# A build-time scheduler with other transfer times: B blocks of the second chunk ahead of the first chunk's convolutions

### What does this kernel compute?

```python
h = _rmsnorm(x, norm_mix_g)
a_val, a_gate, b_gate, c_gate, b_in = jnp.split(h @ w_in, ...)
u = a_val * jax.nn.sigmoid(a_gate)                    # group A
ua, nbuf_a = _causal_dwconv(u, buf_a, w_conv_a)       # width 31
ya = jax.nn.silu(_head_layernorm(ua + b_conv_a, gn_a_g, gn_a_b)) * beta_a
z = c_gate * b_in                                     # group B
zb, nbuf_b = _causal_dwconv(z, buf_b, w_conv_b)       # width 3
yb = b_gate * zb * beta_b
x = x + jnp.concatenate([ya, yb], axis=-1) @ w_out
h = _rmsnorm(x, norm_ffn_g)
upc, nbuf_f = _causal_dwconv(h @ w_up, buf_f, w_conv_f)
gate, val = jnp.split(upc, 2, axis=-1)
x = x + (jax.nn.silu(gate) * val) @ w_down
```

### What does the change do?

Three numbers and one term of the simulation are other ones: a DMA from GpSimd's queue begins to be served no earlier than 8,500 ns, the 16 copies of `spread(0)` land 13,500 ns later, and the added landing times of the fourth B weight and of chunk 2's tokens are 500 and 4,500 instead of 4,000 and 5,000 ns. The recorded operations are the same.

```diff
--- before.py
+++ after.py
@@ -156,7 +156,7 @@
             free[e] = t + c
             if o.dma is not None:
                 k = o.dma[:2] == "u4"
-                server[k] = max(server[k], t + c) + o.nbytes / self.DMA_RATE[k]
+                server[k] = max(server[k], t + c, 0.0 if e != "pool" else 8500.0) + o.nbytes / self.DMA_RATE[k]
                 o.end = server[k] + self.DMA_NS + o.lag
             else:
                 o.end = t + c
@@ -719,7 +719,7 @@
         for s in range(4):
             for q in range(4):
                 dma("sp", U[32 * s:32 * s + 32, q].rearrange("p c n -> p (c n)"), ubf[p][32 * q:32 * q + 32, 8 * s:8 * s + 4 * UW],
-                    reads=[f"ubh{p}"] + [f"ub{p}_{c}" for c in range(4)], writes=[f"{nm}_{s}{q}"], pool="u4", n=16, after=after)
+                    reads=[f"ubh{p}"] + [f"ub{p}_{c}" for c in range(4)], writes=[f"{nm}_{s}{q}"], pool="u4", n=16, after=after, lag=13500.0 if i == 0 else 0.0)
 
     def sample_u():
         p = (NCH - 1) % 2
@@ -887,8 +887,8 @@
         root(st1, t, t + 1, "st1")
         hn1(0, t)
         T1(0, t)
-    dma("pool", wB[3].rearrange("p k n -> p (k n)"), winb[3], writes=["wB3"], pool="wb", n=4, after=["wA0"], lag=4000.0)
-    load_xn(2, eng="pool", after=["wA0"], lag=5000.0)
+    dma("pool", wB[3].rearrange("p k n -> p (k n)"), winb[3], writes=["wB3"], pool="wb", n=4, after=["wA0"], lag=500.0)
+    load_xn(2, eng="pool", after=["wA0"], lag=4500.0)
     setup_rest()
     for t in range(3):
         sq1(1, t)
```

### What did one profiled run look like?

How to read it: one execution, slowest core, us unless ns; L and a number is a source line. 1 busy time by engine, 2 the same in 40 slices (tenths; PEclk the granted TensorE clock), 3 DMA queues, 4 the chain that set the end, 5 groups by cost and what they waited for, 6 DMA issues and landing times.

```text
span 801.3 us, 14995 instructions; the slowest of 8 cores (798.1 to 801.3 us)
## 1 busy us (share of the span) xinstructions
PE 763.6 (95%) x4895; PEld 398.6 (50%) x4952; DVE 561.4 (70%) x640; ACT 403.9 (50%) x642; POOL 214.6 (27%) x281
## 2 busy tenths in 40 slices
PE   5949999999999999999999999999999999999996
PEld 3636555555565644444445445445445444444443
DVE  5524878878786876789899999999999805223233
ACT  4315898496756576565645555555555403111112
POOL 7002210303321311354444434434434400000000
PEclk9988999999999999999999999999999999999998
DMA  8998755694796873131221221311311463532211
GB/s 190 166 245 160 163 131 180 140 260 78 213 171 202 145 185 130 34 59 32 43 48 31 50 41 30 59 32 30 57 30 29 108 159 103 213 106 106 80 75 58
DMA packets 39555, 87.50 MB, mean 109 GB/s; under 512 B 18579, under 2 KB 19091, under 8 KB 39334
## 3 DMA queue, kind: packets, MB, share of 16 engines
q1 hardware_dynamic: 31844, 57.43, 24.9%
q0 software_dynamic: 7488, 28.84, 21.2%
q10 hardware_dynamic: 146, 0.27, 0.1%
HBM read 80.90 MB, written 19.71 MB: 126 GB/s over the span
## 4 chain that ended last, share of the span: by engine, by line
PE 87%; DMA 3%; DVE 3%; issue 3%; ACT 2%; POOL 1%; SPq 0%; DVEq 0%; ACTq 0%; POOLq 0%
PE ps L1120 35%; PE ps L1328 19%; PE ps L691 15%; PE ps L855 8%; PE ps L742 4%; PE ps L1160 3%; DMA arena<-wina 2%; DVE arena L515 2%; DMA arena<-arena 1%; ACT arena L511 1%; PE ps L1352 1%; PE ps L658 1%; DVE arena L527 1%; PE ps L764 1%; PE ps L757 1%
## 5 line engine op out<-in xcount | busy, mean ns | idle before, releaser
L1120 PE MATMUL ps<-arena 128*128 128x512 bf16 x1375 | 304.8, 378 | 2.8 <-DVE arena L515 0.7
L511 ACT ACTIVATE arena<-arena 128x168 f32<-128x168 f32 (+8 forms) x224 | 155.7, 700 | 231.7 <-DVE arena L520 132.3
L515 DVE SCALAR_TENSOR_TENSOR arena<-ps,arena 128x1020 f32<-128x1020 f32 (+2 forms) x200 | 234.6, 1192 | 17.3 <-ACT arena L511 8.8
L515 DVE SCALAR_TENSOR_TENSOR arena<-arena 128x168 f32<-128x168 f32 (+11 forms) x217 | 186.9, 867 | 46.1 <-POOL arena L809 26.5
L1120 PEld LDWEIGHTS ps<-arena 128*128 128x128 bf16 x1408 | 135.5, 97 | 162.8 <-issue 1.6
L691 PE MATMUL ps<-arena 128*128 128x384 bf16 (+1 forms) x960 | 159.1, 324 | 2.1 <-DVE arena L524 1.0
L1328 PE MATMUL ps<-arena 128*128 128x512 bf16 x689 | 151.2, 379 | 0.8
L520 POOL TENSOR_TENSOR arena<-arena 128x1020 bf16<-128x1020 f32 (+2 forms) x88 | 118.1, 1343 | 112.4 <-DVE arena L515 86.1
L511 ACT ACTIVATE arena<-ps,arena 128x1020 f32<-128x1020 f32 (+2 forms) x112 | 109.5, 987 | 50.9 <-PE ps L1120 50.6
L520 DVE TENSOR_TENSOR arena<-ps,arena 128x512 f32<-128x512 f32 (+4 forms) x99 | 60.6, 617 | 100.6 <-PE ps L1328 81.8
L691 PEld LDWEIGHTS ps<-arena 128*128 128x128 bf16 x960 | 92.5, 99 | 60.5 <-issue 8.6
(11 more groups left out here) (45 smaller groups left out, 239.9 us busy)
## 6 DMA issues: line engine op xcount, KB each, us to landing
arena<-xp SPq DMA_DIRECT2D x26, 512.0 KB, 6.4
arena<-wup POOLq DMA_DIRECT2D x22, 512.0 KB, 6.3
arena<-arena SPq DMA_DIRECT2D x96, 104.0 KB, 4.2
x2d<-arena SPq DMA_DIRECT2D x17, 512.0 KB, 4.5
arena<-x2d SPq DMA_DIRECT2D x17, 512.0 KB, 6.9
yp<-arena SPq DMA_DIRECT2D x15, 512.0 KB, 2.6
arena<-wdn POOLq DMA_DIRECT2D x11, 512.0 KB, 6.2
arena<-xp POOLq DMA_DIRECT2D x6, 512.0 KB, 24.4
```

The lines of the kernel that those rows point to most:

```text
L511: P.add("act", lambda e: e.activation(out=out, in_=in_, func=func, **kw), reads=reads, writes=writes, after=after, c=c - 60.0, table=TABLE ...
L515: P.add("dve", lambda e: e.scalar_tensor_tensor(out=out, in0=in0, scalar=scalar, in1=in1, op0=op0, op1=op1), reads=reads, writes=writes, c ...
L1120: ins = e.matmul(ps[:, b, :], lhsT=wv[:, k, 128 * gv:128 * gv + 128], rhs=h2T[:, k, c0:c0 + 512], start=(k == 0), stop=(k == 7))
```

### How long did it take before?

| what | value |
|---|---|
| time, median of 3 runs | 801.7 us (801.24 to 803.47) |
| profiled execution, its own time / its span on the slowest core | 802.8 us / 801.3 us |
| TensorE matmuls (PE) busy | 763.6 us, 95% |
| VectorE (DVE) busy | 561.4 us, 70% |
| ScalarE (ACT) busy | 403.9 us, 50% |
| GpSimd (POOL) busy | 214.6 us, 27% |
| the chain that ended last, by engine | PE 87%, DMA 3%, DVE 3%, issue 3%, ACT 2% |

### What was expected?

TensorE was taken as bound by its queue's order: 9 to 11 us of waiting filled and 2 us of slow matmuls gone, 12 at best, less 3 given back, leaves 9 us saved: 793 us, range 787 to 800.

### Did it help?

Run time stayed within half a per cent, down by 0.32%.

The changed kernel takes 799.99 us (median of 20 runs), the kernel before 802.6 us beside it: ratio 0.9968, 95% interval 0.9958 to 0.9978, so 2.6 us less. Ratios here leave out executions in which one die ran at a lower clock. The profiled execution took 799.77 us; its slowest core (core 7) spans 798.2 us, where it was 801.3 us (core 2).

The account below looks back on a forecast made before the run.

Parts of the forecast that it names:

- The gap closes: TensorE, after 176 matmuls end at 48.6 us: B blocks come forward into its 12.04 us wait for chunk 0's copies.
- 9 to 11 of the 12.04 us: TensorE's wait for the shifted copies of u: six matmul groups of chunk 1, about 9 us, fit into it.
- 2 us of slow matmuls: Just behind TensorE's gap: a matmul group takes 2.74 us instead of 1.48; 2 us of this goes.
- 12 us at best: TensorE's gap: the most the edit saves, from filled waiting and faster matmuls, before anything is given back.
- GpSimd's copy of the 30 carried columns: `halo(1)`, in 50 to 60 us: stands ahead of the B block's product, so VectorE waits 13.06 us for GpSimd.
- 3 us given back to chunk 0's normalization: At chunk 0's third convolution, behind busy VectorE: the moved blocks no longer cover normalization waits, costing 3 us.
- Behind that TensorE is nearly full, so what is saved there should reach the end: TensorE after the gap and chunk 0's normalization: little idle time, so the 9 us left shorten the whole kernel.
- The prediction's rival: Chunk 2's projections still start near 90 us, TensorE idles before them: about 801.5 us; chances 0.14 within 0.3%, 0.07 slower.
- the forecast's 9 us: Whole kernel: the saving left from 12 us at best after 3 us are given back, for 793 us.

### Why was the prediction right or wrong?

The prediction was 793 us, 9 us less than before; measured was a ratio of 0.9968, 2.6 us less. The direction was right, the size was not.

**The gap closes: right.** B blocks were expected to fill 9 to 11 of the 12.04 us for which TensorE waited for the copies of u, and 2 us of slow matmuls behind it to go. These two terms add up to 11 to 13 us (the prediction's "12 us at best" is the middle). The B blocks filled all of the wait, and chunk 1's first convolution came 11.6 us earlier on the median core (95.2 to 83.6 us). GpSimd's copy of the 30 carried columns was indeed what held VectorE: the copy's wait of 14.37 us fell to 0.40, and VectorE's of 13.06 us to 0.76. Putting the later landing of the copies alone into the simulation gave the same time as the whole change (0.9969).

**3 us given back to chunk 0's normalization: wrong place.** The prediction took off 3 us because VectorE was crowded where chunk 0's third convolution waits for it. That convolution waited 0.32 us for VectorE before and 0.30 after, and the 11.6 us lie within the 11 to 13: no 3 us were given back there.

**"Behind that TensorE is nearly full, so what is saved there should reach the end": the step that failed.** TensorE was full behind the gap in the kernel before because the loads that its work needs had landed in time. The last tile of chunk 3's tokens landed 7 to 10 us before the first output projection began, and only 0.6 to 3.9 us before the square on ScalarE that reads it, which stands in ScalarE's queue ahead of work that TensorE needs. This slack was not in the sum. The loads did not move with the work: the output weights and part of the other loads are released by chunk 1's copies, the last of which landed at 65.9 to 67.5 us before and 66.7 to 68.8 us after. The last tile's own load was issued 15 us earlier, but landed at 92.4 us instead of 95.1 on the median core. So 2.6 us of slack to the square (median core) and 2.7 us of earlier landing stood against work that came 11.6 us earlier.

The prediction's rival had named chunk 2's projections as the place where the gain might go, starting near 90 us as before. They began at 75.4 us instead of 90.1 on the slowest cores; the gain went behind them, in chunk 1's normalization.

**The main cause of the small gain:** ScalarE's queue holds the square of chunk 3's last token tile ahead of the second centering square of chunk 1, and that tile's load has not landed. On the slowest core ScalarE waits 5.70 us, TensorE 5.17 us behind it, and the 24 matmuls that follow take 8.01 us, the first half of them at half the clock. Two runs kept the order of the queues and made the load land earlier. With only chunk 3's tokens cut to a quarter the ratio was 0.9928, with the wait down to 2.73 us. With the output weights cut to a quarter as well, TensorE did not wait there, the same 24 matmuls took 5.45 us, and the ratio was 0.9888. That is the forecast's 9 us, but the median core gained 11.4.

The order can mend it too: with chunk 3's tokens landing 9 us later in the simulation, all transfers left as they were, the kernel took 792.6 us (0.9888). So 0.8% of the time hung on an order that puts the square of chunk 3's last tile behind chunk 1's squares; that edit moved a few other operations as well, and their share was not taken apart. The output projection then starts 0.2 us after the last output weight landed, on every core: the next bound.

**The slowest core counts.** The median core gained 4.5 us and the slowest 3.1. Once TensorE waits for a load, each core starts its output projection a fixed 2.5 us after its own tokens landed, and these landed between 89.8 and 94.8 us. The cores' spans, 3.2 us apart before, are 7.3 us apart, and they nearly follow the landings: the earliest is on the core that ends first (790.9 us), but the slowest core's tokens landed at 93.6, not last. The forecast went by one core. Why the landings of one program differ by 5 us between cores was not tried.

### What carries over to other kernels?

When a wait is filled, list the loads that the work behind it needs, and how long before their first use they land. The first use may stand on another engine: here it was a square in ScalarE's queue, 0.6 to 3.9 us after the landing, and not the output projection that came 7 to 10 us after it. If these loads do not come earlier too, the smallest of these slacks limits what can reach the end in that order. In a kernel whose queues are ordered by a simulation, a transfer that the simulation lands too early puts its consumer in front of work that is ready; adding time to that one landing is a small edit, and here it was worth more than the change itself. With eight cores, a wait for a load turns differences between the cores' landings into differences between their ends.

### What did the runs show of the hardware?

A wait of 5.17 us on TensorE cost more than itself. In the changed kernel the granted clock was 0.50 in the first 5 us of the 24 matmuls behind it, the lower of the two levels (1.2 of 2.4 GHz), and 1.00 in their last 2 us (from:to us, length, busy per engine, clock, DMA share, GB/s):

```profile
96.00:101.00 5.00, 5.00 (x13) 1.52 (x13) 3.71 (x2) 4.93 (x7) 0.00 (x0) 0.50 0.00 0
102.00:104.00 2.00, 2.00 (x10) 0.70 (x8) 2.00 (x6) 1.23 (x1) 0.19 (x1) 1.00 0.04 8
```

They took 8.01 us, against 5.45 us for the same matmuls in the same order at a clock of 1.00. The Trainium skill, "TensorE: Matmul & The Clock Gate", Part 1, says that the array falls back to 1.2 of its 2.4 GHz when it has been idle, which agrees.

Loads from two engines' queues took from each other. With chunk 3's tokens (SyncE's queue) at a quarter, the last tile landed at 88.4 us on the median core; with the output weights (GpSimd's queue) at a quarter as well, it landed at 80.4 us. The Trainium skill, "DMA: Bandwidth & Descriptors", section "Issuing engines are not separate DMA queues", says that they run on the same 16 DMA engines and interleave, which agrees.
